# Hybrid decoder layer on eight cores: ten normed input tiles turned by DMA instead of on TensorE

## The chip, the cores and the metric

The kernel runs on one Trainium2 chip, the same program on all 8 cores, one launch. Each core serves one prompt of 2048 tokens and 16 of the 128 sample requests; the weights are the same on all cores and nothing is exchanged. The metric is the device time of the slowest core in microseconds (us), as the median over runs.

## What is computed

One layer of a hybrid decoder (model width 1024), then a last RMSNorm. Cut to what matters here:

```python
xn = rms_norm(x, norm_mix_g)
z = xn @ w_in        # q | k | v | g | gu | gv | a_ret | a_gm
q = rotary(q, pos); k = rotary(k, pos) * (256 ** -0.5)
# retention, 4 heads, chunks of 128 tokens, state carried from chunk to chunk
o, new_state = retention(q, k, v, ret_state0)
branch_ret = (silu(g) * head_rms(o)) @ w_ret_o
branch_gm = chunk_gmlp(gelu(gu), layer_norm(gelu(gv)), gm_ws, gm_bs) @ w_gm_o
m = sigmoid(a_ret) * branch_ret + sigmoid(a_gm) * branch_gm
h = x + m @ w_o
h = h + (silu(f_gate) * f_up) @ w_ffn_down
y = rms_norm(h, norm_final_g)
```

Outputs are y of both groups, the retention states of both, and the normed gv rows of the sample group. Matmuls are in bf16 with fp32 accumulation.

## The kernel before

The tokens of a core are 17 tiles: tile 0 holds the 16 sample rows, tiles 1 to 16 hold 128 prompt tokens each. `XT` holds the normed input in bf16 with the model width on the partitions (8 blocks of 128) and the tokens on the free axis; every projection of the layer reads it. Each engine has a program of its own written out by hand, and semaphores tie them together; `due` leaves out a wait that an earlier one on the same engine already covers.

A tile i of the input reaches `XT` in these steps: SP loads it into `XB` (`x_load`, L1449), ScalarE squares and sums it (`x_square`, L721), GpSimd makes the reciprocal root (`rstd`, L1325 and L1328), VectorE multiplies into `XN[i % 2]` in bf16 (`x_norm`, L997), TensorE turns it in eight 128x128 transposes into a PSUM bank (`xn_t`, L288), and ScalarE copies the bank to `XT` (`x_evac`, L727). In the trace `XB` and `XN` carry the name GT, as they lie in that buffer, and `vb`, `sg`, `go`, `Sb` carry the name TM; the state buffers `SD` and the rotated q and k carry the name MT.

Tiles 0 to 6 (`XAHEAD` is 7) are made before the main loop. The loop runs over n from 0 to 63: head h = n // 16, chunk c = n % 16. In the first head, iteration n = c makes tile c + 7, for c from 0 to 9; the transposes use PSUM bank 7, which the scores of the next chunk use too. The q and k projections are made for blocks of three or four chunks (`BLK`): `qk_pair(m, kk)` (L310) for block m % 5 stands in iterations 0 and 1 for block 1, in 3 and 4 for block 2, in 6 and 7 for block 3, and in 10 and 11 for block 4. The first call for a block reads tiles up to 6, 9, 12 and 16 respectively.

An iteration on TensorE goes: scores (L447), transpose of k (L456), `v_proj(n + 1)` (L317), output of the chunk (L469, L474), state update (L480), `qk_pair` where one is due, `xn_t(c + 7)` in the first head, `g_proj(n + 1)` (L317), the sample group's output and state (L400, L509). SP's queue issues in iteration n: an input tile, `go_move(n - 1)` (a transposing DMA of the gated output, 128x512, L1477), `st_store(n - 1)` (L1470), `st_load(n + 1)` (L1464), and a cosine and sine block where one is due (`cs_load`, L1455). GpSimd's queue loads weights with a cast from f32 (`load_w`, L1304), of which the next head's q and k at c = 1, v at c = 5 and g at c = 9.

The line that makes PE wait for the normed tile and those of the transpose:

```python
if due(xn_ok, i + 1):
    eng.wait_ge(xn_ok, i + 1)
...
    ins = eng.transpose(tr[:, kc, 0:p], XN[i % 2][0:p, kc * 128:(kc + 1) * 128], ident[0:p, 0:p])
```

Of the kernel before, what the change touches and what calls it, by code (L numbers as in the profile page):

```python
# [26 lines left out]
NT = NCH + 1  # L27
# [3 lines left out]
BLAST = [2, 5, 8, 11, 15]  # L31
# [4 lines left out]
XAHEAD = 7  # L36
# [69 lines left out]
def build_program():  # L106
# [27 lines left out]
    def sem(name):  # L134
        g = nc.semaphore(name)
        held.append(g)
        return g.__enter__()
# [81 lines left out]
    d_ln = sem("d_ln"); d_ws = sem("d_ws"); d_gmv = sem("d_gmv"); d_gnf = sem("d_gnf"); d_gfin = sem("d_gfin")  # L219
    d_xr = [sem("d_xr%d" % i) for i in range(3)]; d_y = [sem("d_y%d" % i) for i in range(3)]  # L220
    mh_ok = sem("mh_ok")
    x_sq = sem("x_sq"); x_ve = sem("x_ve"); x_rs = sem("x_rs"); xn_ok = sem("xn_ok"); xt_full = sem("xt_full"); xt_ev = sem("xt_ev")
    qk_full = sem("qk_full"); rot_p = sem("rot_p"); rot_ok = sem("rot_ok")
    v_full = sem("v_full"); g_full = sem("g_full"); v_ev = sem("v_ev"); g_ev = sem("g_ev")
    sc_full = sem("sc_full"); scm_ok = sem("scm_ok"); kt_full = sem("kt_full"); kd_ok = sem("kd_ok")
# [47 lines left out]
    def pe_program(eng):  # L273
# [8 lines left out]
        def xn_t(i, bank):  # L282
            p = trow(i)
            if due(xn_ok, i + 1):
                eng.wait_ge(xn_ok, i + 1)
            tr = bfbank(bank).rearrange("p (a b) -> p a b", b=128)
            for kc in range(8):
                ins = eng.transpose(tr[:, kc, 0:p], XN[i % 2][0:p, kc * 128:(kc + 1) * 128], ident[0:p, 0:p])  # L288
            ins.then_inc(xt_full, 1)

        def qk_pair(m, kk):
            h, b = divmod(m, 5)
            a, e = BLK[b]
            w = wt(("qk", h))
            if due(rot_p, 2 * m + kk):
                eng.wait_ge(rot_p, 2 * m + kk)
            if b == 1 and kk == 0:
                if due(vs_ev, h + 1):
                    eng.wait_ge(vs_ev, h + 1)
                if due(ksv_ok, h + 1):  # L300
                    eng.wait_ge(ksv_ok, h + 1)
            if b == 2 and kk == 0:
                if due(gs_ev, h + 1):
                    eng.wait_ge(gs_ev, h + 1)
            if h == 0:
                if due(xt_ev, BLAST[b] + 2):
                    eng.wait_ge(xt_ev, BLAST[b] + 2)
            for u in range(2):
                for kc in range(8):
                    ins = eng.matmul(PS[:, u, 0:e - a], w[:, kc, kk * 256 + u * 128:kk * 256 + (u + 1) * 128], XT[:, kc, a:e],  # L310
                                     start=(kc == 0), stop=(kc == 7))
            ins.then_inc(qk_full, 1)
# [7 lines left out]
        def v_proj(n):  # L320
            h, c = divmod(n, NCH)
            if h == 0:
                if due(xt_ev, c + 2):
                    eng.wait_ge(xt_ev, c + 2)
            if due(g_ev, n):
                eng.wait_ge(g_ev, n)
            token_proj(("v", h), 2, *tcol(c + 1), v_full)
# [100 lines left out]
        for n in range(N):  # L428
# [8 lines left out]
            if n == 0:  # L437
                if due(xt_ev, 6):
                    eng.wait_ge(xt_ev, 6)
            elif h == 0 and c - 1 + XAHEAD < NT:  # L440
                if due(xt_ev, c - 1 + XAHEAD + 1):
                    eng.wait_ge(xt_ev, c - 1 + XAHEAD + 1)
            if c == 3 and h > 0:
                if due(gos_ev, h):
                    eng.wait_ge(gos_ev, h)
# [44 lines left out]
                token_proj(("g", h), 1, 0, NS, gs_full)  # L490
            if c == 15 and h + 1 < H:
                sample_v(h + 1)
            if h == 0 and c + XAHEAD < NT:
                xn_t(c + XAHEAD, 7)
            if n + 1 < N:
                g_proj(n + 1)
            else:
# [212 lines left out]
    def act_program(eng):  # L710
# [84 lines left out]
        for n in range(N):  # L795
# [35 lines left out]
            if c == 2:  # L831
# [2 lines left out]
                if due(gos_ok, h):  # L834
                    eng.wait_ge(gos_ok, h)
                eng.activation(out=sgs[0:NS, :], in_=PS[0:NS, 1, :], func=AF.Silu).then_inc(gs_ev, 1)
            if h == 0 and c + XAHEAD < NT:
                x_evac(c + XAHEAD, 7)
            if n + 1 < N:
                g_evac(n + 1)  # L840
            else:
# [141 lines left out]
    def dve_program(eng):  # L983
# [5 lines left out]
        def x_norm(i):  # L989
            p = trow(i)  # L990
            if due(x_rs, i + 1):
                eng.wait_ge(x_rs, i + 1)
            if due(d_gmix, 16):
                eng.wait_ge(d_gmix, 16)
            if due(xt_full, i - 1):
                eng.wait_ge(xt_full, i - 1)
            STT(out=XN[i % 2][0:p, :], in0=XB[i % NXB][0:p, :], scalar=stat[0:p, i % 4:i % 4 + 1], in1=gmix[0:p, :],  # L997
                op0=ALU.mult, op1=ALU.mult).then_inc(xn_ok, 1)

# [442 lines left out]
    def sp_program(eng):  # L1442
# [29 lines left out]
        def go_move(n):  # L1472
# [3 lines left out]
                eng.wait_ge(go_ok, n + 1)  # L1476
            eng.dma_start_transpose(out=GT[:, 4 * h:4 * h + 4, a:e], in_=go[n % 2]).then_inc(d_go[n % 2], 16)  # L1477

        def bcast(dst, src, s):
            eng.dma_start(out=dst, in_=src[0:1, :].partition_broadcast(128)).then_inc(s, 16)  # L1480

# [14 lines left out]
        for n in range(N):  # L1496
            h, c = divmod(n, NCH)
            m = 5 * h + CB[c]
            if h == 0 and c + NXB < NT:
                x_load(c + NXB)  # L1500
            if CI[c] == 0 and n == 0:
                cs_load(1)
            if n > 0:
                go_move(n - 1)
                st_store(n - 1)
            if n + 1 < N:
                st_load(n + 1)
            if qk_slot(n) == 1 and m + 2 < 20:
                cs_load(m + 2)
            if c == 15:  # L1510
                if due(s_up, n + 1):
                    eng.wait_ge(s_up, n + 1)
                eng.dma_start(out=rsp[h].rearrange("(hf p) v -> p hf v", p=128), in_=S).then_inc(d_rsp, 16)
# [121 lines left out]
```

## Time and profile before

| | us |
|---|---|
| median of 3 runs | 1545.62 |
| lowest and highest | 1545.61, 1767.34 |
| profiled execution, its own time | 1542.79 |
| profiled execution, span of the slowest core (core 6) | 1541.2 |
| spans of the eight cores | 1535.7 to 1541.2 |
| TensorE busy in the span | 1476.0 |
| VectorE, ScalarE, GpSimd busy | 706.9, 522.7, 237.8 |

The span goes from a core's first instruction to its last; the execution's own time has 1.6 us around it. All times in rows are us from the start of the span of core 6, durations of single instructions are ns where they are said to be. The highest run was a disturbed one.

### The profile page before, as it was taken

How to read it: one execution, taken by the hardware profiler on the slowest of the kernel's cores; microseconds unless marked ns; L12 is line 12 of the kernel's file. 1: busy time of each engine (PE TensorE's matmuls, PEld its weight loads, DVE VectorE, ACT ScalarE, POOL GpSimd, SP SyncE). 2: the span in 40 equal slices, each digit the busy share in tenths (PEclk: the TensorE clock that was granted, in tenths of full speed). 3: DMA queues.
4: the chain of work that ended last, by engine and by line, in shares of the span. 5: the costliest groups of instructions: out<-in, count | busy, mean ns of one | idle time of the engine just before them, and what ended most of it. 6: DMA issues, size and time to landing. Idle time of an engine off the chain costs nothing.

```text
span 1541.2 us, 23650 instructions; the slowest of 8 cores (1535.7 to 1541.2 us)
## 1 busy us (share of the span) xinstructions
PE 1476.0 (96%) x8110; PEld 741.8 (48%) x8110; DVE 706.9 (46%) x850; ACT 522.7 (34%) x913; POOL 237.8 (15%) x442
## 2 busy tenths in 40 slices
PE   5499999999999999999999889999999999999997
PEld 4244444444444445555555445555554555455543
DVE  3177666666766662111156654465224222322246
ACT  2267455555455562111334511145110111011122
POOL 2133222222212221000133300011000000000011
PEclk9699999999999999999999999999999999999999
DMA  8589679969977888050310083154052331230013
GB/s 177 110 202 235 173 174 213 212 173 192 217 194 185 209 186 182 1 82 1 57 29 1 1 139 55 12 153 102 9 76 34 55 56 17 39 55 1 0 67 154
DMA packets 136853, 163.07 MB, mean 106 GB/s; under 512 B 39264, under 2 KB 94944, under 8 KB 136736
## 3 DMA queue, kind: packets, MB, share of 16 engines
q1 hardware_dynamic: 85248, 114.89, 26.7%
q0 software_dynamic: 51488, 46.66, 22.6%
q8 instruction: 68, 1.11, 0.3%
q14 instruction: 49, 0.40, 0.1%
HBM read 155.63 MB, written 44.17 MB: 130 GB/s over the span
## 4 chain that ended last, share of the span: by engine, by line
PE 91%; DMA 4%; ACT 2%; issue 1%; DVE 1%; POOL 1%; SPq 0%; POOLq 0%; ACTq 0%; DVEq 0%
PE PS L317 15%; PE PS L702 11%; PE PS L687 10%; PE PS L691 10%; PE PS L378 7%; PE PS L310 7%; PE PS L643 4%; PE PS L366 4%; PE PS L606 4%; PE PS L547 3%; PE PS L600 3%; DMA W<-w_in 3%; PE PS L561 3%; PE PS L400 2%; PE PS L509 2%; PE PS L480 2%
## 5 line engine op out<-in xcount | busy, mean ns | idle before, releaser
L317 PE MATMUL PS<-W,XT 128*128 128x512 bf16 (+1 forms) x1088 | 260.3, 383 | 25.2 <-DMA W<-w_in 24.7
L1250 DVE TENSOR_TENSOR MT<-PS,TM 128x384 bf16<-128x384 f32 (+2 forms) x110 | 64.7, 588 | 238.6 <-PE PS L691 235.1
L954 ACT ACTIVATE TM<-PS 128x384 f32<-128x384 f32 (+2 forms) x110 | 56.6, 515 | 346.2 <-PE PS L687 284.8
L687 PE MATMUL PS<-XT,W 128*128 128x384 bf16 (+2 forms) x880 | 171.5, 338 | 0.3 <-ACT XT L942 0.3
L691 PE MATMUL PS<-XT,W 128*128 128x384 bf16 (+2 forms) x880 | 171.5, 338 | 0.0
L317 PEld LDWEIGHTS PS<-W,XT 128*128 128x128 bf16 (+1 forms) x1088 | 102.1, 98 | 137.6 <-issue 35.8
L702 PE MATMUL PS<-W,MT 128*128 128x512 bf16 (+1 forms) x748 | 162.3, 379 | 0.0
L310 PE MATMUL PS<-XT,W 128*128 128x384 bf16 (+2 forms) x640 | 118.2, 338 | 3.4 <-DVE MT L1014 2.1
L691 PEld LDWEIGHTS PS<-XT,W 128*128 128x128 bf16 x880 | 86.1, 98 | 67.4
L687 PEld LDWEIGHTS PS<-XT,W 128*128 128x128 bf16 x880 | 85.9, 98 | 67.5 <-issue 0.7
L378 PE MATMUL PS<-GT,W 128*128 128x384 bf16 (+2 forms) x640 | 118.2, 338 | 0.0
L1325 POOL TENSOR_TENSOR stat<-stat,cstt 128x1 f32<-128x1 f32 (+1 forms) x119 | 23.8, 200 | 601.7 <-ACT TM L826 297.2
L702 PEld LDWEIGHTS PS<-W,MT 128*128 128x128 bf16 (+1 forms) x748 | 72.3, 97 | 89.7 <-issue 2.6
L1102 DVE SCALAR_TENSOR_TENSOR TM<-TM,PS 128x1024 f32<-128x1024 f32 x60 | 73.2, 1219 | 68.1 <-PE PS L480 68.1
L1259 DVE TENSOR_TENSOR GT<-PS,GT 128x1024 f32<-128x1024 f32 x48 | 58.8, 1225 | 75.6 <-PE PS L702 75.6
L310 PEld LDWEIGHTS PS<-XT,W 128*128 128x128 bf16 x640 | 62.5, 98 | 55.8 <-issue 3.9
L741 ACT ACTIVATE TM<-PS 128x512 bf16<-128x512 f32 x64 | 38.2, 597 | 146.0 <-PE PS L317 146.0
L1057 DVE TENSOR_TENSOR MT<-PS,TM 128x384 bf16<-128x384 f32 (+2 forms) x40 | 23.5, 588 | 136.9 <-PE PS L378 136.9
L378 PEld LDWEIGHTS PS<-GT,W 128*128 128x128 bf16 x640 | 62.6, 98 | 49.2
L1028 DVE SCALAR_TENSOR_TENSOR MT<-MT,PS 128x1024 f32<-128x1024 f32 x64 | 77.5, 1211 | 1.6 <-PE PS L509 1.4
L600 PE MATMUL PS<-XT,W 128*128 128x384 bf16 (+2 forms) x320 | 63.5, 342 | 7.4 <-DVE MT L1177 7.4
L1328 POOL TENSOR_TENSOR stat<-stat,mhalf 128x1 f32<-128x1 f32 (+1 forms) x119 | 66.4, 558 | 17.1 <-POOL stat L1325 0.2
(119 smaller groups left out, 1889.7 us busy)
## 6 DMA issues: line engine op xcount, KB each, us to landing
MT<-st_in SPq DMA_DIRECT2D x64, 512.0 KB, 5.6
rss<-MT SPq DMA_DIRECT2D x64, 512.0 KB, 3.9
W<-w_in POOLq DMA_DIRECT2D x16, 1024.0 KB, 13.2
W<-w_ffn_in POOLq DMA_DIRECT2D x10, 1024.0 KB, 14.4
GT<-xp SPq DMA_DIRECT2D x16, 512.0 KB, 9.6
TM<-xp SPq DMA_DIRECT2D x16, 512.0 KB, 3.6
yp<-TM SPq DMA_DIRECT2D x16, 512.0 KB, 2.6
TM<-cs SPq DMA_DIRECT2D x12, 384.0 KB, 4.6
```

The source lines that it names most:

```text
L310: ins = eng.matmul(PS[:, u, 0:e - a], w[:, kc, kk * 256 + u * 128:kk * 256 + (u + 1) * 128], XT[:, kc, a:e], start=(kc == 0), stop=(kc == 7))
L317: ins = eng.matmul(PS[0:e - a, bank, :], XT[:, kc, a:e], w[:, kc, :], start=(kc == 0), stop=(kc == 7))
L366: ins = eng.matmul(PS[:, ba, 0:e - a], w[:, kc, fl * 128:(fl + 1) * 128], XT[:, kc, a:e], start=(kc == 0), stop=(kc == 7))
L378: ins = eng.matmul(PS[:, br, 0:e - a], w[:, kc, fl * 128:(fl + 1) * 128], GT[:, kh * 8 + kc, a:e], start=(kh == 0 and kc == 0), stop=(kh = ...
L600: ins = eng.matmul(PS[:, ba, 0:e - a], w[:, kc, fl * 128:(fl + 1) * 128], XT[:, kc, a:e], start=(kc == 0), stop=(kc == 7))
L687: ins = eng.matmul(PS[:, pr[0], 0:e - a], w[:, kc, (fl % 4) * 128:(fl % 4 + 1) * 128], XT[:, kc, a:e], start=(kc == 0), stop=(kc == 7))
L691: ins = eng.matmul(PS[:, pr[1], 0:e - a], w[:, kc, (fl % 4) * 128:(fl % 4 + 1) * 128], XT[:, kc, a:e], start=(kc == 0), stop=(kc == 7))
L702: ins = eng.matmul(PS[0:e - a, pr[j], :], MT[:, kc, a:e], w[:, kc, :], start=(kc == 0), stop=(kc == nk - 1))
L1028: STT(out=SD[n % 3], in0=SD[n % 3], scalar=GAM[n // NCH], in1=PS[:, 4:6, :], op0=ALU.mult, op1=ALU.add).then_inc(sst, 1)
L1102: STT(out=S, in0=S, scalar=CD[h], in1=PS[:, 4:6, :], op0=ALU.mult, op1=ALU.add).then_inc(s_up, 1)
L1250: TT(out=MT[:, un[2], a:e], in0=PS[:, pr[1], 0:e - a], in1=SL[gi % 3][:, 0:e - a], op=ALU.mult).then_inc(f_done, 1)
L1328: eng.tensor_tensor(out=st, in0=st, in1=mhalf[0:p, :], op=ALU.pow).then_inc(s_out, 1)
```

## The change

The ten tiles that are made inside the loop (7 to 16) are no longer turned on TensorE. SP issues for each a transposing DMA from `XN[i % 2]` to `XT` (`xn_move`, 128x1024 in bf16, 256 KB), behind `st_store(n - 1)` and ahead of `st_load(n + 1)` in iteration n = i - 7, once VectorE has made the tile. Two semaphores, `d_xt`, count their landings, for even and odd tiles. TensorE waits for them ahead of `v_proj` and `qk_pair` in the first head (`xt_wait`: the last two tiles up to the one read, by constants); VectorE waits for them before it writes an `XN` buffer again. The eight transposes and ScalarE's copy go for these ten tiles, and so does the wait of the scores for bank 7. Tiles 0 to 6 stay as they were.

```diff
--- before.py
+++ after.py
@@ -219,7 +219,7 @@
     d_ln = sem("d_ln"); d_ws = sem("d_ws"); d_gmv = sem("d_gmv"); d_gnf = sem("d_gnf"); d_gfin = sem("d_gfin")
     d_xr = [sem("d_xr%d" % i) for i in range(3)]; d_y = [sem("d_y%d" % i) for i in range(3)]
     mh_ok = sem("mh_ok")
-    x_sq = sem("x_sq"); x_ve = sem("x_ve"); x_rs = sem("x_rs"); xn_ok = sem("xn_ok"); xt_full = sem("xt_full"); xt_ev = sem("xt_ev")
+    x_sq = sem("x_sq"); x_ve = sem("x_ve"); x_rs = sem("x_rs"); xn_ok = sem("xn_ok"); xt_full = sem("xt_full"); xt_ev = sem("xt_ev"); d_xt = [sem("d_xt0"), sem("d_xt1")]
     qk_full = sem("qk_full"); rot_p = sem("rot_p"); rot_ok = sem("rot_ok")
     v_full = sem("v_full"); g_full = sem("g_full"); v_ev = sem("v_ev"); g_ev = sem("g_ev")
     sc_full = sem("sc_full"); scm_ok = sem("scm_ok"); kt_full = sem("kt_full"); kd_ok = sem("kd_ok")
@@ -288,6 +288,16 @@
                 ins = eng.transpose(tr[:, kc, 0:p], XN[i % 2][0:p, kc * 128:(kc + 1) * 128], ident[0:p, 0:p])
             ins.then_inc(xt_full, 1)
 
+        def xt_wait(t):
+
+            if due(xt_ev, min(t + 1, XAHEAD)):
+                eng.wait_ge(xt_ev, min(t + 1, XAHEAD))
+            for i in (t - 1, t):
+                if i >= XAHEAD:
+                    k = (i - XAHEAD) // 2 + 1
+                    if due(d_xt[i % 2], 16 * k):
+                        eng.wait_ge(d_xt[i % 2], 16 * k)
+
         def qk_pair(m, kk):
             h, b = divmod(m, 5)
             a, e = BLK[b]
@@ -303,8 +313,7 @@
                 if due(gs_ev, h + 1):
                     eng.wait_ge(gs_ev, h + 1)
             if h == 0:
-                if due(xt_ev, BLAST[b] + 2):
-                    eng.wait_ge(xt_ev, BLAST[b] + 2)
+                xt_wait(BLAST[b] + 1)
             for u in range(2):
                 for kc in range(8):
                     ins = eng.matmul(PS[:, u, 0:e - a], w[:, kc, kk * 256 + u * 128:kk * 256 + (u + 1) * 128], XT[:, kc, a:e],
@@ -320,8 +329,7 @@
         def v_proj(n):
             h, c = divmod(n, NCH)
             if h == 0:
-                if due(xt_ev, c + 2):
-                    eng.wait_ge(xt_ev, c + 2)
+                xt_wait(c + 1)
             if due(g_ev, n):
                 eng.wait_ge(g_ev, n)
             token_proj(("v", h), 2, *tcol(c + 1), v_full)
@@ -437,9 +445,6 @@
             if n == 0:
                 if due(xt_ev, 6):
                     eng.wait_ge(xt_ev, 6)
-            elif h == 0 and c - 1 + XAHEAD < NT:
-                if due(xt_ev, c - 1 + XAHEAD + 1):
-                    eng.wait_ge(xt_ev, c - 1 + XAHEAD + 1)
             if c == 3 and h > 0:
                 if due(gos_ev, h):
                     eng.wait_ge(gos_ev, h)
@@ -490,8 +495,6 @@
                 token_proj(("g", h), 1, 0, NS, gs_full)
             if c == 15 and h + 1 < H:
                 sample_v(h + 1)
-            if h == 0 and c + XAHEAD < NT:
-                xn_t(c + XAHEAD, 7)
             if n + 1 < N:
                 g_proj(n + 1)
             else:
@@ -834,8 +837,6 @@
                 if due(gos_ok, h):
                     eng.wait_ge(gos_ok, h)
                 eng.activation(out=sgs[0:NS, :], in_=PS[0:NS, 1, :], func=AF.Silu).then_inc(gs_ev, 1)
-            if h == 0 and c + XAHEAD < NT:
-                x_evac(c + XAHEAD, 7)
             if n + 1 < N:
                 g_evac(n + 1)
             else:
@@ -992,8 +993,12 @@
                 eng.wait_ge(x_rs, i + 1)
             if due(d_gmix, 16):
                 eng.wait_ge(d_gmix, 16)
-            if due(xt_full, i - 1):
-                eng.wait_ge(xt_full, i - 1)
+            if i < XAHEAD + 2:
+                if due(xt_full, i - 1):
+                    eng.wait_ge(xt_full, i - 1)
+            else:
+                if due(d_xt[i % 2], 16 * ((i - XAHEAD) // 2)):
+                    eng.wait_ge(d_xt[i % 2], 16 * ((i - XAHEAD) // 2))
             STT(out=XN[i % 2][0:p, :], in0=XB[i % NXB][0:p, :], scalar=stat[0:p, i % 4:i % 4 + 1], in1=gmix[0:p, :],
                 op0=ALU.mult, op1=ALU.mult).then_inc(xn_ok, 1)
 
@@ -1476,6 +1481,12 @@
                 eng.wait_ge(go_ok, n + 1)
             eng.dma_start_transpose(out=GT[:, 4 * h:4 * h + 4, a:e], in_=go[n % 2]).then_inc(d_go[n % 2], 16)
 
+        def xn_move(i):
+            a, e = tcol(i)
+            if due(xn_ok, i + 1):
+                eng.wait_ge(xn_ok, i + 1)
+            eng.dma_start_transpose(out=XT[:, :, a:e], in_=XN[i % 2]).then_inc(d_xt[i % 2], 16)
+
         def bcast(dst, src, s):
             eng.dma_start(out=dst, in_=src[0:1, :].partition_broadcast(128)).then_inc(s, 16)
 
@@ -1503,6 +1514,8 @@
             if n > 0:
                 go_move(n - 1)
                 st_store(n - 1)
+            if h == 0 and c + XAHEAD < NT:
+                xn_move(c + XAHEAD)
             if n + 1 < N:
                 st_load(n + 1)
             if qk_slot(n) == 1 and m + 2 < 20:
```

TensorE, first head, iteration 3 of the program before, from the chunk's output (L469 `scm` times `vb`) through the q projection of block 2 and the transposes of tile 10 to the sample group's output. W0 and W2 are weight slots.

```order
L469 MATMUL PS<-TM 128x512 [waits scm_ok,kd_ok]
L474 MATMUL PS<-TM,MT 128x512 [waits sb_ok]
L474 MATMUL PS<-TM,MT 128x512
L480 MATMUL PS<-TM 128x512 [waits sst]
L480 MATMUL PS<-TM 128x512
L310 MATMUL PS<-XT,W0 128x384 [waits gs_ev]
L310 MATMUL PS<-XT,W0 128x384 x15
L288 MATMUL PS<-identt,GT 128x128 [waits xn_ok]
L288 MATMUL PS<-identt,GT 128x128 x7
L317 MATMUL PS<-W2,XT 128x512 [waits v_ev]
L317 MATMUL PS<-W2,XT 128x512 x7
```

The same place of TensorE in the changed program (its lines stand 5 to 9 further down).

```order
L474 MATMUL PS<-TM 128x512 [waits scm_ok,kd_ok]
L479 MATMUL PS<-TM,MT 128x512 [waits sb_ok]
L479 MATMUL PS<-TM,MT 128x512
L485 MATMUL PS<-TM 128x512 [waits sst]
L485 MATMUL PS<-TM 128x512
L319 MATMUL PS<-XT,W0 128x384 [waits gs_ev,d_xt0,d_xt1]
L319 MATMUL PS<-XT,W0 128x384 x15
L326 MATMUL PS<-W2,XT 128x512 [waits v_ev]
L326 MATMUL PS<-W2,XT 128x512 x7
```

The transposes are gone from between the q projection and `g_proj`, and the q projection has taken on the wait for the landings of tiles 8 and 9.

SP's queue in iterations 1 and 2 of the program before. GT<-xp is an input tile, GT<-TM the gated output, rss<-MT and MT<-st_in the sample states, TM<-cs the cosines and sines.

```order
L1477 DMA_TRANSPOSE GT<-TM 128x4x128 [waits go_ok]
L1470 DMA rss<-MT 128x2x512 [waits sst]
L1464 DMA MT<-st_in 128x2x512
L1455 DMA TM<-cs 128x2x384 [waits rot_p]
L1449 DMA GT<-xp 128x1024 [waits xn_ok]
L1477 DMA_TRANSPOSE GT<-TM 128x4x128 [waits go_ok]
L1470 DMA rss<-MT 128x2x512 [waits sst]
L1464 DMA MT<-st_in 128x2x512 [waits d_so0,sd_bf]
```

The same two iterations in the changed program.

```order
L1482 DMA_TRANSPOSE GT<-TM 128x4x128 [waits go_ok]
L1475 DMA rss<-MT 128x2x512 [waits sst]
L1488 DMA_TRANSPOSE XT<-GT 128x8x128 [waits xn_ok]
L1469 DMA MT<-st_in 128x2x512
L1460 DMA TM<-cs 128x2x384 [waits rot_p]
L1454 DMA GT<-xp 128x1024
L1482 DMA_TRANSPOSE GT<-TM 128x4x128 [waits go_ok]
L1475 DMA rss<-MT 128x2x512 [waits sst]
L1488 DMA_TRANSPOSE XT<-GT 128x8x128 [waits xn_ok]
L1469 DMA MT<-st_in 128x2x512 [waits d_so0,sd_bf]
```

Tiles 8 and 9 now pass through this queue, each behind the store of a state and ahead of the load of the next; tile 9 is the last one that the q projection above reads.

## Rows read from the trace of the kernel before

**Rows 1.** The page: span, busy time, and the chain that ended last.

```profile
span 1541.2 us, 23650 instructions; the slowest of 8 cores (1535.7 to 1541.2 us)
...
PE 91%; DMA 4%; ACT 2%; issue 1%; DVE 1%; POOL 1%; SPq 0%; POOLq 0%; ACTq 0%; DVEq 0%
```

**Rows 2.** Waits from 0 to 380 us: who waited for whom, us, times, longest.

```profile
PE PS L288 <- DVE GT L997: 6.9, 5, 3.0
```

**Rows 3.** Timeline of PE: start us, us, line, operation, idle before and its releaser.

```profile
66.12 3.57 PE L317 MATMUL PS<-W,XT 128*128 128x512 bf16 x8 [8.80 <-DMA W<-w_in]
...
99.88 2.76 PE L310 MATMUL PS<-XT,W 128*128 128x384 bf16 x16
102.48 0.61 PE L288 MATMUL PS<-identt,GT 128*128 128x128 bf16 x8
102.92 1.89 PE L317 MATMUL PS<-W,XT 128*128 128x512 bf16 x8
...
119.44 0.61 PE L288 MATMUL PS<-identt,GT 128*128 128x128 bf16 x8 [0.89 <-DVE GT L997]
...
122.23 0.60 PE L509 MATMUL PS<-TM 16*128 16x512 bf16 x2
...
126.09 2.76 PE L310 MATMUL PS<-XT,W 128*128 128x384 bf16 x16
```

**Rows 4.** Timeline of PE in iteration 10: the q projection of block 4.

```profile
159.73 3.62 PE L310 MATMUL PS<-XT,W 128*128 128x512 bf16 x16
```

**Rows 5.** Timeline of DVE and ACT in iterations 1, 2, 5 and 9.

```profile
81.73 1.28 DVE L997 SCALAR_TENSOR_TENSOR GT<-GT,stat 128x1024 bf16<-128x1024 f32 x1 [1.13 <-POOL stat L1328]
...
90.93 1.28 DVE L997 SCALAR_TENSOR_TENSOR GT<-GT,stat 128x1024 bf16<-128x1024 f32 x1 [0.96 <-POOL stat L1328]
...
118.01 1.28 DVE L997 SCALAR_TENSOR_TENSOR GT<-GT,stat 128x1024 bf16<-128x1024 f32 x1 [1.01 <-POOL stat L1328]
119.21 1.21 DVE L1102 SCALAR_TENSOR_TENSOR TM<-TM,PS 128x1024 f32<-128x1024 f32 x1
...
151.93 1.28 DVE L997 SCALAR_TENSOR_TENSOR GT<-GT,stat 128x1024 bf16<-128x1024 f32 x1 [1.01 <-POOL stat L1328]
...
117.28 0.59 ACT L734 CAST TM<-PS 128x512 bf16<-128x512 f32 x1
```

**Rows 6.** Timeline of SP's queue: start us, us of issue.

```profile
76.43 1.31 SPq L1477 DMA_TRANSPOSE GT<-TM  x1
...
89.53 2.50 SPq L1477 DMA_TRANSPOSE GT<-TM  x1
92.12 1.30 SPq L1470 DMA_DIRECT2D rss<-MT  x1
```

**Rows 7.** L1477, all 64, then the L1470 issued at 92.1: issue in ns, landing.

```profile
L1477 SPq DMA_TRANSPOSE GT<-TM x64: 1188/1232/3392, 76.4 to 580.2; - x64
...
DMA to landing us min/median/max: 2.4/4.2/12.9
...
L1470 SPq DMA_DIRECT2D rss<-MT x1: 1297/1297/1297, 92.1 to 92.1; - x1
DMA to landing us min/median/max: 10.8/10.8/10.8
```

**Rows 8.** DMA queues at 76.4 to 79.2, 87 to 99, 123.5 to 124.5, 156.5 to 157.5: packets, MB, share.

```profile
q1 hardware_dynamic: 544, 0.13, 22.9%
...
q0 software_dynamic: 2025, 1.02, 80.2%
q1 hardware_dynamic: 668, 0.98, 43.7%
...
q0 software_dynamic: 4, 0.00, 7.0%
...
q0 software_dynamic: 20, 0.02, 45.5%
```

**Rows 9.** Windows of core 6: us, busy (x count) of five engines, PEclk, DMA share, GB/s.

```profile
68.00:70.00 2.00, 1.98 (x8) 0.76 (x6) 0.02 (x1) 0.21 (x1) 0.00 (x0) 0.57 0.00 0
```

## The prediction

> **What bounds the kernel now.** I read the page first: its parts on busy time and on the chain that ended last. PE is busy for 1476.0 of 1541.2 us, and 91% of the chain is PE [rows 1]. So whatever PE no longer does shortens the kernel, and whatever PE newly waits for lengthens it, one for one; the other engines and the DMAs count only where PE waits for them. Next I read the table of waits for the first 380 us. The part that the change touches is small: before transposes PE stood idle for 6.9 us in 5 places, the longest 3.0 [rows 2]. Then the timeline of PE in the first head, which gives both the price of a transposed tile and the time at which each tile is read [rows 3, 4]. Last came SP's queue and the DMAs, since the new path lies there: SP's timeline, the times to landing, and the packets by queue in chosen windows [rows 6 to 8]. The reader is to see two different states there. Where only SP's queue moves data, a transposing DMA lands in 2.4 us; around a weight load the longest takes 12.9 [rows 7].
>
> **What the change removes.** In iteration 3 the transposes start at 102.48 and the next projection at 102.92 [rows 3]: eight transposes hold PE for 0.44 us (their 0.61 us overlaps the next matmul). Ten tiles give 10 x 0.44 = 4.4 us. In iterations without a q projection ahead of them, the transposes also waited for VectorE: 0.89 us in iteration 5 [rows 3], and the same in 8 and 9. Of the 6.9 us in 5 places [rows 2] 3 x 0.89 = 2.7 us is therefore of the loop; the other two belong to tiles that stay as they are. With the transposes gone PE goes straight on at 118.55 (119.44 - 0.89). What is late next there? `v_ev`, done at 117.28 + 0.59 = 117.87 [rows 5], is covered by 0.7 us. The sample group's output at 122.23 moves to 120.90 [rows 3], and the state update it waits for ends at 119.21 + 1.21 = 120.42 [rows 5], so 0.5 us of cover is left. I take the whole gain, 7.1 us; its lower bound is the 4.4 alone. ScalarE's ten copies of 1 us lie off the path, as no wait of PE in these rows ends on them, and cost or give nothing. The dropped wait for bank 7 likewise.
>
> The Trainium skill has this trade the other way round: its page "VectorE: DVE Perf Modes", under Rules for kernel authors, advises TensorE for a 128x128 transpose where PSUM will do as the destination, and DMA otherwise. Its section on the three transpose paths gives 390 ns on TensorE and 1309 ns by DMA. By these the 80 transposes removed would be worth an estimated 31 us; the trace shows 0.44 us for eight [rows 3], so the pipelined price decides and the sum goes by it.
>
> **What it adds on SP's queue.** A transposing DMA of 128x512 is 544 packets and takes 22.9% of sixteen engines over 2.8 us [rows 8], so 0.64 us of all of them; a tile of 128x1024 is twice that, 1.3 us. SP spends 1.2 us to issue one of the small ones (median, 3.4 at most) [rows 7], so about 2.5 us for a tile. Behind it in the queue wait the state load, the cosines, the next input tile and the gated output. The state load slips furthest: it used to go right behind the store, now it goes behind VectorE's norm and 2.5 us of issue, nearly 5 us later. I price it at nothing, since it is loaded more than one iteration (8 to 9 us) ahead; if that cover is gone it is the fourth case below. VectorE's new wait, for the landing two tiles earlier, has some 18 us and costs nothing.
>
> **Where PE now waits.** `v_proj` reads a tile five iterations after it is made, so only the q projections matter: tile 9, made in iteration 2 and read in 3; tile 12, made in 5 and read in 6; tile 16, made in 9 and read in 10.
>
> Tile 9. VectorE makes it by 90.93 + 1.28 = 92.2 [rows 5]. SP issues the gated output at 89.53 for 2.50 us and the store from 92.12 to 93.4 [rows 6]; the new DMA goes then. The store ahead of it on the same queue landed 10.8 us after 92.12, at 102.9 [rows 7]. This is the stretch in which the weight load has the DMA engines: from 87 to 99 the GpSimd queue held 80.2% and SP's queue got through 668 packets in 12 us, 56 per us [rows 8]. So the tile lands at 102.9 plus its own 1.3, plus 1.3 for tile 8, which went into the same backlog at 81.73 + 1.28 = 83.0 [rows 5]: 105.5. PE wants it at 99.88 less three tiles of 0.44, 98.6 [rows 3]. I take a wait of 6.9 us. The lower bound is none: issued at 93.4 and landing in twice the shortest 2.4 us it would be there at 98.2. The upper one is 14 us: all 1088 packets at 56 per us take 19.4 us, to 112.8.
>
> The clock. After an idle time of 8.80 us eight matmuls took 3.57 us [rows 3], with a granted clock of 0.57 between 68 and 70 us [rows 9], mostly the 1.2 GHz level; at 2.4 GHz the same eight take 1.89. A long wait thus costs 1.7 us more. I count this once, for tile 9, and none for waits of 1 or 2 us.
>
> Tile 12. It is made by 118.01 + 1.28 = 119.3 [rows 5] and wanted at 126.09 - 0.44 - 0.89 = 124.8 [rows 3], which leaves 5.5 us. The median landing of a half-sized one, 4.2 us [rows 7], plus 1.3 / 2 for the other half is 4.9. But the first packets of the weight load of v come at about 124.4 (4 of them from 123.5 to 124.5) [rows 8], and whatever is left of the tile then goes at 56 packets per us. Half the tile caught would be 544 / 56 = 9.7 us. I take 1.5, between 0 and 10, near the lower end, as the queue ahead holds only one store.
>
> Tile 16. Made by 153.2 [rows 5], wanted at 159.73 - 1.33 = 158.4 [rows 4], so 5.2 us; the weight load of g starts only at 156.5 to 157.5 (20 packets) [rows 8]. I take 0.5, between 0 and 10.
>
> **The sum.** -4.4 - 2.7 + 6.9 + 1.7 + 1.5 + 0.5 = +3.5 us, from the profiled execution's own 1542.8 (span 1541.2 and 1.6 around it) to 1546.3. The median of the runs, 1545.6, stands 2.8 above that execution, so I predict 1549.1. A measurement of this kernel can tell about 2%, 31 us, from no change, and the forecast is far inside.
>
> **The rivals.** *No wait at all (not slower).* Tile 9 arrives by 98.6 because the engines serve SP's queue better than the store's 10.8 us suggests. For it: 98.2 is possible by the shortest landing. Against it: everything SP issued around 92 took over 10 us. It decides at a landing 5.2 us after 93.4. Time: 1545.6 - 7.1 = 1538.5. Chance 0.2.
>
> *All three tiles caught by weight loads.* One is issued on GpSimd's queue shortly before each of them is needed. If each takes 11 us from issue, like the store [rows 7], tile 9 comes at 104.4 + 1.3 (7.1 late), tile 12 at 130.3 (5.5 late), tile 16 at 164.2 (5.8 late), and the clock falls three times (5.1). Sum: -7.1 + 18.4 + 5.1 = +16.4, or 1562. Against it: the packets of the later two loads start 5 us after VectorE is done [rows 5, 8]. Chance 0.2. The DMA figure of the Trainium skill's page "VectorE: DVE Perf Modes" (section on the three transpose paths), eight times 1309 ns taken one after another, is an estimated 10.5 us to landing and would lead to nearly the same; the trace's 2.4 us for four blocks [rows 7] speaks against it where the queue is free.
>
> *SP's queue becomes the bound.* The state loads come late in some ten iterations and PE waits for VectorE's state update, 1 us each: 10 us on top of the forecast, 1559. For it: 2.5 us more of issue in an iteration of 9. Against it: the cover of more than one iteration. Chance 0.05.
>
> The forecast itself (tile 9 late, the other two by little) has 0.55, and its own range is 1544 to 1555. With parts of both neighbours the range is 1539 to 1562. Nothing here reaches 31 us except a mix of the upper bounds (14 + 10 + 10 + 5 - 7 = 32) or something I don't see: faster 0.01, same 0.97, slower 0.02.
>
> **What would show it.** In the profile after: no transposes on PE between 70 and 160 us; a wait of PE's q projection for a DMA of XT in iteration 3, near 99 us, of about 7 us, and a low clock for a few us behind it; short waits or none at the q projections of iterations 6 and 10; the 0.89 us gaps gone; a landing of about 12 us for tile 9 and about 5 for tiles 12 and 16. No wait in iteration 3 makes the prediction wrong towards faster; waits of 5 us or more in all three, or waits of VectorE for sample states, towards slower.

## The result and the profile after

The changed kernel takes 1552.18 us (median of 9 runs), the kernel before 1545.61. The ratio is 1.0053, with a 95% interval from 1.0034 to 1.0072: 5 to 11 us slower, well inside the 2% that were named as no change, but clear of zero. Disturbed runs are left out of ratios and of means over runs. The profiled execution took 1552.0 us, with a span of 1550.4 on core 3.

The page's first line and the waits of PE on three cores (core 3, the slowest; core 5; core 1) from 68 to 380 us. L319 is the q and k projection, L485 the state update, L1033 VectorE's update of a sample state.

```profile
span 1550.4 us, 23469 instructions; the slowest of 8 cores (1534.2 to 1550.4 us)
...
PE PS L319 <- DMA XT<-GT: 11.0, 2, 5.9
PE PS L485 <- DVE MT L1033: 2.9, 3, 1.2
...
PE PS L319 <- DMA XT<-GT: 12.0, 2, 6.3
...
PE PS L319 <- DMA XT<-GT: 4.5, 1, 4.5
```

Where PE waited for VectorE ahead of transposes [rows 2], it now waits for the landing of a tile. Which tile, the timeline of PE on core 3 shows:

```profile
95.64 0.59 PE L485 MATMUL PS<-TM 128*128 128x512 bf16 x2
101.36 5.14 PE L319 MATMUL PS<-XT,W 128*128 128x384 bf16 x16 [5.13 <-DMA XT<-GT]
106.33 1.89 PE L326 MATMUL PS<-W,XT 128*128 128x512 bf16 x8
...
153.58 0.59 PE L485 MATMUL PS<-TM 128*128 128x512 bf16 x2 [1.13 <-DVE MT L1033]
...
166.82 5.71 PE L319 MATMUL PS<-XT,W 128*128 128x512 bf16 x16 [5.92 <-DMA XT<-GT]
```

The projection of iteration 3 waits 5.13 us for tile 9 and then takes 5.14 us in the place of 2.76 [rows 3]. That of iteration 10 waits 5.92 us for tile 16 and takes 5.71 in the place of 3.62 [rows 4]. The clock is the reason for the longer projections: the window from 101 to 105 us on core 3 (columns as in [rows 9]) has a granted clock of 0.50, the 1.2 GHz level, after 5 us in which PE was idle.

```profile
101.00:105.00 4.00, 3.64 (x12) 1.75 (x13) 0.00 (x0) 0.00 (x0) 0.00 (x0) 0.50 1.08 287
```

SP's queue on core 3 (start, us of issue), with the tiles as XT<-GT. These answer to [rows 6].

```profile
88.45 0.52 SPq L1475 DMA_DIRECT2D rss<-MT  x1
89.06 6.71 SPq L1488 DMA_TRANSPOSE XT<-GT  x1
95.94 0.45 SPq L1469 DMA_DIRECT2D MT<-st_in  x1
...
122.34 1.23 SPq L1488 DMA_TRANSPOSE XT<-GT  x1
...
128.56 7.30 SPq L1488 DMA_TRANSPOSE XT<-GT  x1
136.02 0.46 SPq L1469 DMA_DIRECT2D MT<-st_in  x1
...
155.31 3.02 SPq L1488 DMA_TRANSPOSE XT<-GT  x1
```

Of the ten tiles the fastest is issued in 1.23 us and the two next to a weight load in 6.71 and 7.30; the other seven take 1.34 to 3.38. For so long SP issues nothing else. The landings, of tile 9 alone and of all ten (issue in ns, then us to landing; they answer to [rows 7]):

```profile
L1488 SPq DMA_TRANSPOSE XT<-GT x1: 6709/6709/6709, 89.1 to 89.1; - x1
...
DMA to landing us min/median/max: 12.2/12.2/12.2
...
L1488 SPq DMA_TRANSPOSE XT<-GT x10: 1230/2556/7302, 71.6 to 155.3; - x10
...
DMA to landing us min/median/max: 2.9/7.2/14.9
```

DMA queues (packets, MB, share of the engines, which goes over 100% where packets overlap): SP's queue from 70 to 160 us before and after, then both queues after, with GpSimd's issue of g's weights: from 84 to 89 us, from 155 to 160 us (SP's alone has packets there), and from 160 to 166.7 us.

```profile
q1 hardware_dynamic: 11472, 15.08, 60.3%
...
q1 hardware_dynamic: 21093, 17.94, 83.5%
...
q0 software_dynamic: 1038, 0.53, 102.3%
q1 hardware_dynamic: 104, 0.12, 8.0%
...
q1 hardware_dynamic: 1807, 1.34, 103.9%
...
155.32 0.98 POOL L1309 DMA_DIRECT2D W<-w_in  x1
...
q0 software_dynamic: 564, 0.58, 80.3%
q1 hardware_dynamic: 1157, 0.44, 59.0%
```

Two things are to be seen. Next to a weight load, from 84 to 89 us, SP's queue gets 8% of the engines. The Trainium skill, "DMA: Bandwidth & Descriptors", section "Issuing engines are not separate DMA queues", has DMAs of all issuing engines run on the same 16 and interleave, and these rows agree. But from 155 to 160 us there is no weight packet at all, and SP's queue alone fills the engines; its share from 70 to 160 us went from 60.3% to 83.5%. Tile 16, issued at 155.31, is not there when PE wants it at 160.90 (166.82 less 5.92). In the 6 us that it still takes, the load of g's weights, issued at 155.32, has 80.3%. So this trace alone does not say which of the two makes tile 16 late; the experiments below do.

**A measure for each core.** The rest of the kernel doesn't change, so I compare the stretch from the first scores of head 0 to the first scores of head 1 on each core. On core 3 after the change it runs from 66.41 to 217.28, 150.87 us, by these rows of the timeline:

```profile
66.41 0.42 PE L452 MATMUL PS<-MT 128*128 128x128 bf16 x2
...
217.28 0.28 PE L452 MATMUL PS<-MT 128*128 128x128 bf16 x2
```

Iterations are the distances between scores. All values are worked out in this way from the one profiled execution of each kernel.

| core | 0 | 1 | 2 | 3 | 4 | 5 | 6 | 7 | mean |
|---|---|---|---|---|---|---|---|---|---|
| stretch before | 138.7 | 138.8 | 139.1 | 139.2 | 139.2 | 138.6 | 138.7 | 139.2 | 138.9 |
| stretch after | 142.5 | 138.8 | 140.9 | 150.9 | 146.0 | 148.8 | 140.6 | 139.8 | 143.5 |
| iteration 3 (9.3 before) | 15.9 | 16.0 | 11.7 | 16.5 | 16.0 | 18.8 | 16.0 | 15.9 | 15.8 |
| iteration 6 (9.3 before) | 8.8 | 8.8 | 15.9 | 8.8 | 16.1 | 16.7 | 11.3 | 8.8 | 11.9 |
| iteration 10 (9.4 before) | 13.6 | 9.7 | 9.4 | 18.4 | 9.4 | 9.4 | 9.4 | 10.1 | 11.2 |

An iteration without a wait takes 8.8 us in the place of 9.3. Tile 9 is late on every core. Tile 12 is in time on four cores and costs 2.5 to 7.9 us on the other four; tile 16 costs nothing or under 1 us on six cores, 4.2 on core 0 and 9.0 on core 3. What decides between the cores is not shown: GpSimd issues the load of v's weights 0.6 us behind tile 12 on all eight. The kernel is timed by the slowest of eight, and over eight runs of the changed kernel that was core 3, 2, 0, 2, 7, 0, 0 and 4, at 1550.8 us on the mean where the mean of all cores was 1542.6. In 33 runs of the kernel before, beside experiment 1, the two were 1543.6 and 1539.8. The mean core lost 3 us, the slowest 7. From the first scores of head 1 to the end every core takes 1331 to 1334 us in both kernels.

### The profile page after: what moved, and what is told of

It reads as the page before. It is cut to its first block, busy times and chain, and to the rows that moved or that the text cites. A ratio compares the mean times of both kernels' runs of the same rounds, so it can differ in the third digit from the quotient of the medians.

```text
span 1550.4 us, 23469 instructions; the slowest of 8 cores (1534.2 to 1550.4 us)
## 1 busy us (share of the span) xinstructions
PE 1477.2 (95%) x8030; PEld 737.8 (48%) x8030; DVE 706.9 (46%) x850; ACT 513.8 (33%) x903; POOL 238.9 (15%) x442
## 3 DMA queue, kind: packets, MB, share of 16 engines
q1 hardware_dynamic: 95808, 117.51, 27.9%
## 4 chain that ended last, share of the span: by engine, by line
PE 88%; DMA 5%; SPq 2%; ACT 1%; DVE 1%; issue 1%; POOL 1%; POOLq 0%; ACTq 0%; DVEq 0%
PE PS L326 14%; PE PS L705 10%; PE PS L690 10%; PE PS L694 10%; PE PS L386 7%; PE PS L319 7%; PE PS L646 4%; PE PS L374 4%; PE PS L609 3%; PE PS L550 3%; PE PS L603 3%; PE PS L564 3%; DMA W<-w_in 3%; PE PS L408 2%; PE PS L512 2%; PE PS L485 2%
## 5 line engine op out<-in xcount | busy, mean ns | idle before, releaser
L326 PE MATMUL PS<-W,XT 128*128 128x512 bf16 (+1 forms) x1088 | 261.0, 384 | 20.7 <-DMA W<-w_in 20.2
L690 PE MATMUL PS<-XT,W 128*128 128x384 bf16 (+2 forms) x880 | 171.5, 338 | 0.3 <-ACT XT L943 0.3
L694 PE MATMUL PS<-XT,W 128*128 128x384 bf16 (+2 forms) x880 | 171.5, 338 | 0.0
L319 PE MATMUL PS<-XT,W 128*128 128x384 bf16 (+2 forms) x640 | 124.1, 349 | 13.2 <-DMA XT<-GT 11.0
L319 PEld LDWEIGHTS PS<-XT,W 128*128 128x128 bf16 x640 | 64.0, 100 | 69.8 <-issue 20.9
L1062 DVE TENSOR_TENSOR MT<-PS,TM 128x384 bf16<-128x384 f32 (+2 forms) x40 | 23.5, 588 | 136.9 <-PE PS L386 136.9
L1033 DVE SCALAR_TENSOR_TENSOR MT<-MT,PS 128x1024 f32<-128x1024 f32 x64 | 77.5, 1211 | 6.2 <-DMA MT<-st_in 4.9
L603 PE MATMUL PS<-XT,W 128*128 128x384 bf16 (+2 forms) x320 | 63.3, 342 | 7.4 <-DVE MT L1182 7.4
```

What stands on the lines that cost most here:

```text
L326: ins = eng.matmul(PS[0:e - a, bank, :], XT[:, kc, a:e], w[:, kc, :], start=(kc == 0), stop=(kc == 7))
L603: ins = eng.matmul(PS[:, ba, 0:e - a], w[:, kc, fl * 128:(fl + 1) * 128], XT[:, kc, a:e], start=(kc == 0), stop=(kc == 7))
L690: ins = eng.matmul(PS[:, pr[0], 0:e - a], w[:, kc, (fl % 4) * 128:(fl % 4 + 1) * 128], XT[:, kc, a:e], start=(kc == 0), stop=(kc == 7))
L694: ins = eng.matmul(PS[:, pr[1], 0:e - a], w[:, kc, (fl % 4) * 128:(fl % 4 + 1) * 128], XT[:, kc, a:e], start=(kc == 0), stop=(kc == 7))
L1033: STT(out=SD[n % 3], in0=SD[n % 3], scalar=GAM[n // NCH], in1=PS[:, 4:6, :], op0=ALU.mult, op1=ALU.add).then_inc(sst, 1)
```

## The experiments

Times are medians, and ratios go by runs of the kernel before that were made beside each group: its median was 1544.8 beside experiments 1, 2, 4, 6 and 12, 1545.1 beside 3, 5, 7 and 8, and 1545.3 beside 9, 10 and 11. Stretches and waits are those of one profiled execution each.

**1. Weight loads at chunks 3, 6 and 10 (on the changed kernel).**

```diff
-            if c == 1:      # load_q(h + 1)
+            if c == 3:
-            if c == 5:      # load_v(h + 1)
+            if c == 6:
-            if c == 9:      # load_g(h + 1)
+            if c == 10:
```

> The changed kernel with the next head's weight loads issued at chunks 3, 6 and 10 instead of 1, 5 and 9, so that none is in flight while tile 9, 12 or 16 is on its way. Theory (the tiles are late because of the weight loads): PE has no wait for XT of over 0.5 us on any core, iterations 3, 6 and 10 take 8.8, 8.8 and 9.4 us like their neighbours, the stretch from the first scores of head 0 to the first scores of head 1 falls from 143.5 us (mean of eight cores after the change) to 132, and the kernel takes 1538 to 1540 us, some 7 less than the kernel before. Rival (the tiles are late because SP's own queue is in the way, loads or not): waits of 3 us or more stay in iteration 3, the stretch stays above 138 and the time above 1545.

1542.8, ratio 0.9982 (0.9959 to 1.0004); stretch 137.7 on the mean. Iteration 3 fell to 8.8 us on all eight cores, but iteration 6 rose to between 12.0 and 17.8. Neither case came in whole. On core 6 the wait for XT, the two loads of q and k (GpSimd's queue), and the packets of both queues from 116.7 to 126.7 us, while tile 12 was on its way:

```profile
PE PS L319 <- DMA XT<-GT: 5.8, 1, 5.8
...
98.48 1.86 POOL L1309 DMA_DIRECT2D W<-w_in  x2
...
q1 hardware_dynamic: 2729, 2.59, 113.3%
...
q0 software_dynamic: 2, 0.00, 0.0%
```

The loads landed 13 and 18 us after issue, the second near 118 us. Tile 12 was issued at 116.7, and only two weight packets moved in the 10.0 us that it took. The other seven cores have at most one such packet beside tile 12, and still it was 2.1 to 5.8 us late on all eight. So the weight load next to it makes tile 9 late, and here SP's own queue makes tile 12 late. That the load leaves this queue with a backlog, and so delays tile 12 after all, is likely, but no run separates it.

**2. The same loads in the kernel before.**

> The kernel before with the same later weight loads. Theory: their place is worth nothing by itself, the stretch from the first scores of head 0 to those of head 1 stays at 139 us on every core and the time at 1545 within 1.5 us. Rival (the loads disturb something else in the first head, so that a gain of the last kernel would be theirs): the stretch falls by over 1 us.

1545.0, ratio 0.9993 (0.9974 to 1.0012), stretch 139.0. Their place is worth nothing without the new DMAs.

**3. Weight loads at chunks 6, 10 and 12.** The same edit with other numbers.

> The changed kernel with the next head's weight loads at chunks 6, 10 and 12: q and k go once tile 12 is read, v and g once tile 16 is read, so that no weight packets are in flight while one of the three tiles is. Theory (weight loads make the tiles late; in the run with chunks 3, 6 and 10 the end of the q and k load still met tile 12): iterations 3, 6 and 10 at 8.8, 8.8 and 9.4 us on all cores, the stretch from the first scores of head 0 to those of head 1 at 132 to 133 us, the kernel at 1538. Rival (SP's own traffic, which the ten new DMAs lengthen, is enough to be late): waits of 1 us or more stay at iterations 3, 6 or 10 on several cores, stretch 135 or more, 1541 or more.

1540.2, ratio 0.9967 (0.9957 to 0.9977), stretch 134.8 on the mean (132.7 to 136.9). Iteration 3 is at 8.8 us everywhere; a wait for XT is left in iteration 6 on five cores and in iteration 10 on all. On core 2:

```profile
PE PS L319 <- DMA XT<-GT: 3.1, 2, 1.9
PE PS L485 <- DVE MT L1033: 1.5, 2, 1.1
```

No weight packet moves on any core while one of the three tiles is on its way. So the rival holds for tiles 12 and 16: SP's own traffic is enough for 1.1 to 4.5 us of wait a core. The time stood between the two expectations, and both causes act.

**4. Seven tiles by DMA, the three that are read one iteration later on TensorE.** The list of moved tiles replaces the bound `XAHEAD`, with semaphore counts to match.

```diff
+MOVED = [7, 8, 10, 11, 13, 14, 15]
-            if h == 0 and c + XAHEAD < NT:
+            if h == 0 and c + XAHEAD in MOVED:
                 xn_move(c + XAHEAD)
```

> Only tiles 7, 8, 10, 11, 13, 14 and 15 go by DMA; tiles 9, 12 and 16, which a q projection reads one iteration after they are made, are turned on TensorE as before. Theory: no wait for XT on PE; 7 x 0.44 + 0.89 = 4.0 us less than before: the stretch 135 us, the kernel 1541.6. Rival (the transposing DMAs hold up the state loads and the rest of SP's queue wherever they are): waits of PE for VectorE's state update of 1 us or more in all stay, the stretch is 138 or more and the time 1545 or more.

1539.8, ratio 0.9958 (0.9938 to 0.9979), stretch 134.8 (134.4 to 135.7). The waits of its slowest core have no DMA among them (L297 are the transposes that stayed, L1016 the norm), and the state update's wait is 0.7 us:

```profile
PE PS L297 <- DVE GT L1016: 1.5, 2, 0.9
...
PE PS L495 <- DVE MT L1047: 0.7, 1, 0.7
```

**5. Its counterpart: only tiles 9, 12 and 16 by DMA.**

> Only tiles 9, 12 and 16 go by DMA, the other seven are turned on TensorE as before: the counterpart of the run with the seven. Gain 3 x 0.44 + 2 x 0.89 = 3.1 us. If a tile is late by its own passage through the weight load, the waits stay as in the changed kernel: 4 to 5 us and the slow clock in iteration 3 (16 us) on most cores, stretch 143 to 146 on the mean, 1550 or more. If it is late because the DMAs of the other tiles fill SP's queue, the wait of iteration 3 falls to 3 us or less, and those of iterations 6 and 10 to nothing: stretch 139 or less, 1545.

1553.1, ratio 1.0054 (1.0040 to 1.0068), stretch 141.0 on the mean. Iteration 3 took 10.4 to 15.6 us, with waits for tile 9 of 1.0 to 3.9 us. Iteration 10 was at its length of before on all cores and iteration 6 on seven; core 2 lost 6.5 us in iteration 6 and, at a stretch of 150.5, set the time. So tile 9 is late mainly by its own way through the weight load, and the seven other tiles add some 2 us to that (13.7 us against 15.8 for iteration 3 on the mean). They are most of what makes tiles 12 and 16 late: on the mean of the cores 0.8 us is left of the one and nothing of the other. The mean stretch lies between the two expectations, and the kernel is still as slow as the changed one, as the slowest core times it.

**6. Filling the wait for tile 9 with idle matmuls.** Their result is overwritten; nothing is left out.

```diff
+                if b == 2 and kk == 0:
+                    for _ in range(80):
+                        eng.matmul(PS[:, 0, 0:128], ident[:], ident[:], start=True, stop=True)
                 xt_wait(BLAST[b] + 1)
```

> The changed kernel with 80 idle 128x128 matmuls (4.5 us at full clock, their result is overwritten) ahead of PE's wait for tile 9. Theory (the long q projection of iteration 3, about 5.1 us for 16 matmuls in the place of 2.76, is the clock after an idle wait): the projection takes 2.8 to 3.3 us, iteration 3 takes 13.5 to 14 us instead of 15.9, and the stretch is 2 us shorter on the mean of the cores, 141.5. Rival (the matmuls are slow for another cause, such as the transposing DMA writing XT): the projection stays at 5 us and iteration 3 at 15.9 or more.

Timeline of PE on core 1:

```profile
97.77 4.63 PE L318 MATMUL PS<-identt 128*128 128x128 bf16 x80
102.25 2.76 PE L322 MATMUL PS<-XT,W 128*128 128x384 bf16 x16
```

The projection is back at 2.76 us, and iteration 3 took 13.3 us on six cores (13.7 and 14.0 on the others). The 80 matmuls fill 4.5 us, about as long as most cores had waited, so the clock is worth 2.6 us there. The kernel took 1552.3 all the same, ratio 1.0037 (1.0008 to 1.0066), with a stretch of 143.0: iteration 10 rose to between 13.3 and 20.2 us on six cores. That the earlier tiles' shorter wait made tile 16 later is possible, as the DMAs have less time to catch up, but no run isolates it or sets it apart from the spread between executions.

**7. Each tile behind the state load.**

```diff
-                xn_move(c + XAHEAD)
             if n + 1 < N:
                 st_load(n + 1)
+            if h == 0 and c + XAHEAD < NT:
+                xn_move(c + XAHEAD)
```

> The changed kernel with each tile's DMA behind the state load of its iteration instead of ahead of it. If the state loads are late because they wait behind the tile (the term that the prediction put at nothing), PE's waits for VectorE's state update (0.2 to 2.9 us a core) vanish and the tiles come 1 to 3 us later: iteration 3 at 17 us or more. If the state loads are late because the DMA engines are full, the waits for the state update stay.

One run: 1552.2, mean stretch 141.9. The waits for VectorE's state update, which three cores of the changed kernel had (2.9, 0.7 and 0.4 us), are gone on all, so there the state loads had been late because they stood behind the tile. The tiles were not later by 1 to 3 us on every core, as iteration 3 took 11.2 to 16.6, but core 1 waited 13.3 us for two tiles.

**8. One iteration more of lead.** Eight tiles are made ahead of the loop and the input tiles are loaded one iteration earlier.

```diff
-XAHEAD = 7
+XAHEAD = 8
-            if h == 0 and c + NXB < NT:
-                x_load(c + NXB)
+            if h == 0 and c + NXB + 1 < NT:
+                x_load(c + NXB + 1)
```

> The changed kernel with eight tiles made ahead of the loop instead of seven, so that each DMA has one more iteration, 8.8 us, before its tile is read; input tiles are loaded one iteration earlier for it. The longest wait seen on any core was 6.3 us, so by every theory that has the tiles late by their landing the waits for XT go altogether: stretch 132 us, kernel 1538, 7 us below the kernel before. Rival (the full queue is the bound and more lead only moves the wait to the state update): the stretch stays at 138 or more with PE waiting for VectorE.

The profiled execution had no wait for XT on any core and a stretch of 131.5 (131.0 to 132.3), 7.4 less than before, as expected. But it was the fastest of the runs, with 1540.2; their median is 1547.1, ratio 1.0012 (1.0002 to 1.0022). Its loop began at 70.5 us on the mean, 3.6 later than before, since GpSimd issued g's weights behind tile 7's root, at 58.1 us on the mean in the place of 54.1.

**9. The same with g's weights ahead of that root.**

> The kernel with eight tiles ahead and a tile's DMA one iteration before its use, but GpSimd issues the load of g's weights ahead of tile 7's reciprocal root instead of behind it. In the last kernel the stretch of the first head was 131.5 us, 7.4 less than before, while the loop began 3.6 us later (first scores at 70.5 us on the mean of the cores, 66.9 before), since the load went at 60.4 us, behind that root, instead of 55.1. Theory: with the load back at 55 us the first scores come at 67 us and the stretch stays at 131.5 to 132.5, so that the kernel takes 1537.5 to 1538.5. Rival (the later start comes from tile 7's transposes or the input tile loaded one iteration earlier): the first scores stay at 70 us and the kernel at 1543 or more.

1546.4, ratio 0.9994 (0.9981 to 1.0008). The loop began at 67.4, as the theory had it, but the stretch was 139.4 on the mean: iteration 7 took 10.3 to 18.3 us. On core 5, the load of v's weights, SP's queue with the landing of the state load in it, and then VectorE and PE:

```profile
120.92 0.98 POOL L1312 DMA_DIRECT2D W<-w_in  x1
...
120.30 3.33 SPq L1492 DMA_TRANSPOSE XT<-GT  x1
123.79 1.84 SPq L1473 DMA_DIRECT2D MT<-st_in  x1
...
DMA to landing us min/median/max: 16.3/16.3/16.3
...
132.83 9.13 SPq L1492 DMA_TRANSPOSE XT<-GT  x1
...
140.17 1.22 DVE L1035 SCALAR_TENSOR_TENSOR MT<-MT,PS 128x1024 f32<-128x1024 f32 x1 [8.08 <-DMA MT<-st_in]
...
141.54 1.01 PE L485 MATMUL PS<-TM 128*128 128x512 bf16 x2 [7.20 <-DVE MT L1035]
```

No tile is late any more, but the state load of 123.79, issued behind a tile and next to the weight load, lands only at 140.1. VectorE waits 8.08 us for it and PE 7.20 us for VectorE; on the eight cores this load took 12.3 to 17.0 us. The 9.13 us that the next tile holds SP come behind it and are not the cause. More lead doesn't take the wait away, it hands it on to the next user of the queue. Experiment 8's profile didn't show this; its scattered runs leave room for it.

**10. to 12. g's weights earlier still.** GpSimd issues them right behind the landing of v's, ahead of tile 6's root:

```diff
-        for i in range(4, XAHEAD):
+        for i in range(4, 6):
             rstd(i, trow(i), i % 4, eps0, x_sq, x_ve, x_rs)
         ...
         load_g(0)
+        for i in range(6, XAHEAD):
+            rstd(i, trow(i), i % 4, eps0, x_sq, x_ve, x_rs)
```

With eight tiles ahead:

> The same with the load of g's weights ahead of tile 6's reciprocal root too, right behind the landing of v's weights at about 49 us. The root waits for ScalarE's sum behind an eviction of v, to 54 us. If g's weights are what the loop's start waits for, the first scores come 4 to 6 us earlier, at 62, and the kernel takes 1532 to 1534. If the DMA engines are busy with input tiles until then, nothing is gained: 1537.5 to 1538.5.

1541.7, ratio 0.9978 (0.9966 to 0.9990): the loop began at 63.9, the stretch was 140.9 with the waits of experiment 9. In the kernel before, as a control:

> The kernel before with the load of g's weights ahead of tile 6's reciprocal root, as a control for the last kernel: the same gain at the start, first scores at 62 us, the stretch at 139, the kernel at 1539.5 to 1541.5, so that the transposing DMAs with more lead remain worth 7 us. If the gain of the last kernel belongs to the DMAs, this one stays at 1545.

1539.7, ratio 0.9961 (0.9948 to 0.9974), loop from 63.7, stretch 138.9. The gain at the start is its own. With the seven tiles of experiment 4:

> Seven tiles by DMA (7, 8, 10, 11, 13, 14, 15; those that a q projection reads one iteration after they are made stay on TensorE) together with the earlier load of g's weights, which alone gave 1539.7 in the kernel before. If the two gains are separate, they add: 4.9 and 5.7 us below 1545, first scores at 64 us, stretch 135 us, kernel 1534 to 1536. Rival (with the earlier start the state loads meet the weight load, as in the two kernels with eight tiles ahead): PE waits for VectorE's state update in iterations 4 to 7, the stretch is over 138 and the kernel 1538 or more.

1532.9, ratio 0.9929 (0.9912 to 0.9946): 11.9 us below the kernel before and 19 below the changed one, with a stretch of 134.4 to 135.1, no wait for a DMA in the loop and at most 0.8 us for a state. Expected were 1534 to 1536: the two gains add, and a little more came. The profiled execution has its first scores at 58.6 on the mean, not at 64, and why is open. This is the fastest version that was tried.

## Why the prediction came out as it did

The forecast was 1549.1, 3.5 us more than before; measured were 1552.2 and 6.6 more (8.2 by the ratio). The direction was right, and so was tile 9 behind the weight load as the largest cost; two terms were too small and one put at nothing was not nothing.

- **What goes (7.1 us).** Measured 7.4: a core without late tiles has a stretch of 131.5 against 138.9 (experiment 8; core 1 after the change, less its 7.2 us of tile 9, gives the same). The 0.44 us was right (9.25 to 8.81 us for iteration 7), the iterations with a gap gave 1.5 us where 1.33 was counted, and the covers held.
- **Tile 9 (6.9 us, and 1.7 for the clock).** Its landing took 12.2 us on core 3, forecast about 12. The wait was shorter, 5.1 us there and 2.7 to 6.3 on the eight cores, 4.6 on the mean, since the tile was issued 7.1 us before PE wanted it on core 3 and not 5.2: there the gated output and the store ahead of it took 1.78 and 0.52 us to issue, not 2.50 and 1.30. The clock cost 2.6 us (experiment 6) instead of 1.7, since I had read it from eight matmuls, and here sixteen long ones follow. Together 7.0 us on the mean where 8.6 were forecast. Experiment 1 shows the cause, the weight load, on all eight cores, and experiment 6 the clock. Nor is a short wait always free of it, as I had counted: on core 0 a wait of 2.32 us ahead of tile 16 left the projection at 5.30 us in the place of 3.62, while 2.69 us ahead of tile 9 on core 2 cost nothing (2.76).
- **Tiles 12 and 16 (1.5 and 0.5 us).** This is the step that failed. On the mean of the cores they cost 3.1 and 1.8 us, over twice the forecast. Worse, I priced on one core, by a mean, what goes from nothing to 9.0 us between the cores. On the mean of the cores the stretch grew by 4.6 us, close to the 3.5, but by 11.7 on the slowest; the time follows the worst core. That the time still came within 3.1 us of the forecast is luck in part: tile 9 was priced too high and the spread left out.
- **Why these were mis-sized.** I took the median landing of all 64 gated outputs, 4.2 us. Those at the place of tiles 12 and 16 stand in the trace of the kernel before and were not read: issued 1.2 us behind the loads of v's and g's weights, they took 11.6 and 10.7 us.

```profile
119.98 0.98 POOL L1304 DMA_DIRECT2D W<-w_in  x1
...
121.16 1.56 SPq L1477 DMA_TRANSPOSE GT<-TM  x1
...
DMA to landing us min/median/max: 11.6/11.6/11.6
...
153.91 0.98 POOL L1304 DMA_DIRECT2D W<-w_in  x1
...
155.08 2.46 SPq L1477 DMA_TRANSPOSE GT<-TM  x1
...
DMA to landing us min/median/max: 10.7/10.7/10.7
```

I also looked for the first packets of the weight loads only. Experiment 3 has these out of the way and still 1.1 to 4.5 us of wait: SP's own queue, 1056 packets a tile (95808 less 85248 on the two pages, by ten), is enough.

- **SP's queue and the state loads (0 us).** The issue of a tile took 1.2 us where the queue was free, half my 2.5, but 6.7 and 7.3 next to a weight load, which I had not considered. The state loads behind it cost core 3, the slowest, 2.9 us and five cores nothing, and experiment 7 removes the wait. The fourth case, at 0.05, was thus a part of what happened, and in experiment 9 nearly all of it.

## What to carry to other kernels

Moving work from a full engine to a queue with idle time pays only for pieces whose consumer is far away: seven tiles with two or more iterations of slack gained 5 us, three with one iteration lost 8. Read a landing time beside the traffic that will be in flight at that moment, the issuing queue's own included, and ask what stands behind the new DMA. Where a cost differs from core to core and the kernel is timed by the slowest of several, the price is above the mean: here 7 us for a mean of 3. And take a landing time from the DMAs issued at the same place of the loop, not from the median of all.

## What the runs showed of the hardware

The issue of one tile's transposing DMA held SP for anything between 1.22 and 10.56 us (both in the changed kernel, the latter on core 2 next to the load of v's weights). On core 3 it was 1.23 to 7.30 us, where plain DMAs of SP took 0.39 to 1.55 us from 70 to 160 us. A tile of 256 KB was issued no slower than one of 128 KB where the queue was free (1.23 us against a median of 1.23 [rows 7]). After 5 us without work PE ran its next 4 us at the 1.2 GHz level (core 3, granted clock 0.50); with the wait filled by matmuls it stayed at 2.4 GHz (experiment 6, 1.00). A wait of 2.3 us brought the clock down on core 0 (0.60 and 0.55 from 162 to 166 us), one of 2.7 us on core 2 did not (1.00 from 95 to 97 us).
